# Who sends the weight loads: SyncE, or GpSimd from the ninth load on

### What is the reference?

```python
def swiglu_ffn(x, w_gate_up, w_down):
    g, u = jnp.split(x @ w_gate_up, 2, axis=-1)
    return (jax.nn.silu(g) * u) @ w_down

def reference(x, ...):
    y = swa_sink_attention(x, w_in, sinks, w_out)   # x @ w_in, window attention, @ w_out
    x = layer_norm(DEEPNORM_ALPHA * x + y, ln_g[0, 0], ln_b[0, 0])
    return layer_norm(DEEPNORM_ALPHA * x + swiglu_ffn(x, w_gate_up, w_down), ln_g[0, 1], ln_b[0, 1])
```

### Which lines change?

The loop that issues loads becomes a function that both SyncE and GpSimd call: SyncE for loads 0 to 7, GpSimd, after its bias tiles, for load 8 and all later ones (82 of 90), on its own queue, whose descriptors are made in software. The waits are the same. Loads of GpSimd count their landing on semaphores of their own.

```diff
--- before.py
+++ after.py
@@ -92,13 +92,16 @@
     GU_END = [END["gu", c] for c in range(FF_CHUNKS)]
     RAW = 16
     LOADS = loads_of(STREAM)
+
+    BY_SYNC = 8
     LOAD_OF = [n for n, load in enumerate(LOADS) for _ in range(load.count)]
 
+
     ARRIVED = {}
-    uses = [0] * RAW
+    uses = [[0] * RAW, [0] * RAW]
     for n, load in enumerate(LOADS):
-        uses[load.first % RAW] += 16
-        ARRIVED[n] = (load.first % RAW, uses[load.first % RAW])
+        uses[n >= BY_SYNC][load.first % RAW] += 16
+        ARRIVED[n] = (load.first % RAW, uses[n >= BY_SYNC][load.first % RAW])
 
     IN_FLIGHT = 8 * PIECE_COLS
 
@@ -198,6 +201,12 @@
         ps = ctx.enter_context(nc.psum_tensor("ps", [P, 8, BANK], F32))
 
         raw_in = [sem(f"raw_in{s}") for s in range(RAW)]
+        pool_raw_in = [sem(f"pool_raw_in{s}") for s in range(RAW)]
+
+        def landed(n):
+            place, count = ARRIVED[n]
+            return (raw_in if n < BY_SYNC else pool_raw_in)[place], count
+
         head_in = sem("head_in")
         xh_in = sem("xh_in")
         ln2_rows_in = sem("ln2_rows_in")
@@ -264,22 +273,24 @@
         def half(h):
             return lanes(h, T)
 
+        def load_weights(engine, some):
+            for n in some:
+                last = LOADS[n].first + LOADS[n].count - 1
+                if last == RAW - 1:
+
+                    engine.wait_ge(w_used, KV_END + 1)
+                if last >= RAW:
+                    engine.wait_ge(w_used, last - RAW + 1)
+                if landed_before(n) >= 0:
+                    engine.wait_ge(*landed(landed_before(n)))
+                at = LOADS[n].first % RAW * PIECE_COLS
+                engine.dma_start(ring[:, at:at + AT[n + 1] - AT[n]], source(n)).then_inc(landed(n)[0], 16)
+
         @block.sync
         def _(sp):
             sp.dma_start(head[:, :], head_rows).then_inc(head_in, 16)
             sp.dma_start(xh, x_halo).then_inc(xh_in, 16)
-            for n, load in enumerate(LOADS):
-                last = load.first + load.count - 1
-                if last == RAW - 1:
-
-                    sp.wait_ge(w_used, KV_END + 1)
-                if last >= RAW:
-                    sp.wait_ge(w_used, last - RAW + 1)
-                if landed_before(n) >= 0:
-                    place, count = ARRIVED[landed_before(n)]
-                    sp.wait_ge(raw_in[place], count)
-                at = load.first % RAW * PIECE_COLS
-                sp.dma_start(ring[:, at:at + AT[n + 1] - AT[n]], source(n)).then_inc(raw_in[load.first % RAW], 16)
+            load_weights(sp, range(BY_SYNC))
 
             for made, n in enumerate((1, 0)):
                 sp.wait_ge(out_made, made + 1)
@@ -319,6 +330,8 @@
                         pool.wait_ge(alpha_made, 1)
                     nc.gpsimd.tensor_scalar(bias[half(h), pair, :], dist[half(h), :], -SLOPE[2 * pair + h], None,
                                             ALU.mult).then_inc(bias_made, 1)
+
+            load_weights(pool, range(BY_SYNC, len(LOADS)))
 
             pool.wait_ge(ln2_made, SPREADS)
             pool.wait_ge(act_centered, 1)
@@ -730,8 +743,7 @@
                 if piece.kind == "e" and piece.chunk == piece.part == 0:
                     pe.wait_ge(hm_made, FF_CHUNKS)
                 if i == LOADS[LOAD_OF[i]].first:
-                    place, count = ARRIVED[LOAD_OF[i]]
-                    pe.wait_ge(raw_in[place], count)
+                    pe.wait_ge(*landed(LOAD_OF[i]))
                 if piece.kind == "kv":
                     step = kv_piece(i, piece)
                 elif piece.kind == "q":
```

### What did one profiled run look like?

How to read it: one execution, slowest core, us unless ns; L and a number is a source line. 1 busy time by engine, 2 the same in 40 slices (tenths; PEclk the granted TensorE clock), 3 DMA queues, 4 the chain that set the end, 5 groups by cost and what they waited for, 6 DMA issues and landing times.

```text
span 533.6 us, 4192 instructions; the slowest of 8 cores (531.0 to 533.6 us)
## 1 busy us (share of the span) xinstructions
PE 400.9 (75%) x1824; PEld 149.2 (28%) x1824; DVE 35.8 (7%) x115; ACT 32.4 (6%) x81; POOL 25.7 (5%) x47
## 2 busy tenths in 40 slices
PE   5799999997988685867657667666767677776594
PEld 1343334632322341312212213212212122221141
DVE  2001042303100000000000000000000000000003
ACT  0000031310010000000000000000000000000010
POOL 6830000000000000000000000000000000000000
PEclk9989899997788989898998998989899988898987
DMA  8999999999999999999999999999999999999992
GB/s 238 339 340 345 339 343 345 336 340 349 344 335 348 345 343 346 346 346 346 338 348 344 341 349 346 344 341 346 345 334 343 353 339 351 341 351 344 348 331 103
DMA packets 13705, 178.66 MB, mean 335 GB/s; under 512 B 1524, under 2 KB 1780, under 8 KB 3064
## 3 DMA queue, kind: packets, MB, share of 16 engines
q1 hardware_dynamic: 13536, 178.32, 97.2%
q10 hardware_dynamic: 152, 0.08, 0.1%
HBM read 177.87 MB, written 0.52 MB: 334 GB/s over the span
## 4 chain that ended last, share of the span: by engine, by line
DMA 92%; PE 6%; DVE 1%; issue 0%; SPq 0%; DVEq 0%
DMA raw<-in_w_rows 92%; PE ps L582 4%; PE ps L587 2%; PE ps L619 1%; DVE y_row L553 0%; DVE y_row L542 0%; DVEq L131 0%; PE ps L684 0%; SPq L270 0%; SPq L269 0%; SPq L280 0%; SPq L282 0%; DVE stats L487 0%; DVE meanvar L489 0%; DVE rstd L504 0%
## 5 line engine op out<-in xcount | busy, mean ns | idle before, releaser
L597 PE MATMUL ps<-raw,x1t 128*64 128x512 f32 x704 | 183.0, 668 | 76.6 <-DMA raw<-in_w_rows 75.9
L597 PEld LDWEIGHTS ps<-raw,x1t 128*64 128x64 f32 x704 | 54.3, 151 | 197.9 <-issue 111.4
L607 PE MATMUL ps<-raw,hm 128*64 128x384 f32 (+2 forms) x480 | 81.2, 483 | 33.9 <-DMA raw<-in_w_rows 33.8
L607 PEld LDWEIGHTS ps<-raw,hm 128*64 128x64 f32 x480 | 34.3, 144 | 86.5 <-issue 71.2
L597 PE MATMUL ps<-raw,head 128*64 128x512 f32 x128 | 31.6, 636 | 0.0
L607 PE MATMUL ps<-raw,o_cols 128*64 128x512 f32 x128 | 31.5, 631 | 0.0
L528 DVE TENSOR_TENSOR hm<-sg,ps 128x256 f32<-128x256 f32 x11 | 4.6, 421 | 372.5 <-ACT sg L392 372.5
L385 ACT ACTIVATE gu_rows<-ps 128x512 f32<-128x512 f32 x11 | 6.6, 597 | 320.6 <-PE ps L597 320.6
L325 POOL TENSOR_TENSOR y_row<-y_row,ln 128x384 f32<-128x384 f32 x1 | 1.0, 994 | 497.4 <-ACT y_row L417 497.4
L582 PE MATMUL ps<-raw 128*128 128x512 f32 x32 | 18.9, 747 | 5.9 <-DMA raw<-in_w_rows 5.9
L320 POOL TENSOR_SCALAR bias<-head 64x192 f32<-64x192 f32 x32 | 21.9, 684 | 5.5 <-DMA head<-in_head 2.9
(11 more groups left out here) (76 smaller groups left out, 111.4 us busy)
## 6 DMA issues: line engine op xcount, KB each, us to landing
raw<-in_w_rows SPq DMA_DIRECT2D x82, 2048.0 KB, 24.4
raw<-in_w_rows SPq DMA_DIRECT2D x4, 512.0 KB, 22.4
raw<-in_w_rows SPq DMA_DIRECT2D x2, 768.0 KB, 21.4
raw<-in_x_halo SPq DMA_DIRECT2D x1, 1024.0 KB, 8.8
head<-in_head SPq DMA_DIRECT2D x1, 632.0 KB, 6.1
raw<-in_w_rows SPq DMA_DIRECT2D x2, 256.0 KB, 22.6
out_rows<-y_row SPq DMA_DIRECT2D x1, 256.0 KB, 2.2
out_rows<-y_row SPq DMA_DIRECT2D x1, 192.0 KB, 2.1
```

The costliest lines, as they stand in the source:

```text
L597: step = nc.tensor.matmul(ps[half(h), bank, :], lhs(piece.part, b), slot[:, columns(2 * b + h)], start=first, stop=last)
L607: step = nc.tensor.matmul(ps[half(h), bank, 0:width], lhs, slot[:, cols], start=first, stop=last)
```

### How long did it take before?

| | us |
|---|---|
| median of 3 runs | 535.45 (535.44 to 536.38) |
| the profiled execution, its own time | 535.7 |
| its span on the slowest core (core 3) | 533.6 |
| spans of all cores | 531.0 to 533.6 |
| busy, of that span: TensorE matmul | 400.9 (75%) |
| VectorE / ScalarE / GpSimd busy | 35.8 / 32.4 / 25.7 |

### What did the forecast say?

The prediction took the kernel to be bound by its stream of weights through the DMA engines. Moving issues counted 0, the switch gained at most 0.3 us, small losses added half a microsecond: no change, 536.0 us, range 532.5 to 541.0.

### Did it help?

Run time went up by 0.55%.

The changed kernel takes 539.05 us (538.77 to 539.21) against 535.86 us (535.44 to 536.38) for the kernel before on the same chip: a ratio of 1.0055, 95% interval 1.004 to 1.0069. It is 3.2 us slower. The profiled execution took 539.05 us, its span on the slowest core (core 0) is 537.2 us.

The account below looks back on a forecast made before the run.

Parts of the forecast that it names:

- the one on the end: At the kernel's end, GpSimd was said to have only one multiply left after its last load; no cost was put on it.
- The stream: Weight loads through the DMA engines: packets with software-written descriptors run as fast, 0.61 us each; half a microsecond added for small losses.
- the strongest way to slower: Over about 490 us of weight loads, each packet costs 1% more for its descriptor fetch, giving 541 us; chance of slower 0.35.
- The issues: 82 of 90 load issues moved to GpSimd: even 7 us each is hidden under 18.3 us of queued work; term 0.
- The hand-over: Switch from SyncE's load 7 to GpSimd's load 8: load 8 goes out a few us earlier, gaining 0.3 us at most.

### Why the prediction's range held and its "no change" did not

The forecast was 536.0 us, no change, with a range of 532.5 to 541.0 us. The time was 539.05 us, in the range, but 0.55% slower (0.4 to 0.69%) and so not "no change". That it fell inside the range was luck: the upper bound was there for slower packets, and what cost time was something else.

**The main cause of the loss is GpSimd's drain in the barrier that ends the program.** A drain is an instruction that waits until an engine has finished its work; each engine makes one before the barrier. GpSimd's took 1.10 us when SyncE issued every load, almost all of it GpSimd's last multiply (0.99 us), and 7.82 us after GpSimd had issued 82 loads (software DMAs, as their descriptors are made in software). SyncE's wait at the barrier went from 0.2 us to between 3.0 and 3.4 us on the eight cores. The drain grows with the number of software DMAs: 1.19 us after 1, 4.47 us after 41, 7.82 us after 82, so 0.082 us each, (7.82 - 1.10) / 82. It was the same 4.47 us whether the 41 were the first or the last ones. With a drain added to the changed kernel behind GpSimd's last load, the final one fell to 1.09 to 1.49 us and the time was level with the kernel before (1.0001, 0.9985 to 1.0017). And with no software DMA at all, nine short multiplies that made GpSimd 7.3 us late at the end cost 0.56% (0.43 to 0.68%), where the changed kernel on the same chip cost 0.59% (0.45 to 0.73%). TensorE's clock is not the cause either: in those runs its mean granted value was 0.919 with the late multiplies and 0.921 in the kernel before. One result the drain does not explain: with 41 loads on GpSimd, the drain hidden and SyncE's wait at 0.2 us, the time was still 0.21% up (0.06 to 0.37%), and why is open.

**The step that failed** is the one on the end: GpSimd was said to have only one multiply left after its last load, and so to add nothing. That counted instructions with data and put the drain behind them at nothing. The trace of the kernel before had the slack to set a price against. On core 3 GpSimd's drain ended at 528.8 + 1.1 = 529.9 us and SyncE came to the barrier at 533.4 us: 3.5 us of slack, because SyncE must wait for the stores (3.5 to 4.0 us over the eight cores). A drain longer by 6.7 us therefore costs 6.7 - 3.5 = 3.2 us on that core and 2.7 us where the slack is 4.0; the measured time rose by 3.2 us. The length of that drain could not be read from the kernel before, which has no software DMA; that GpSimd has about 3.5 us of slack at the end and no more could.

**The stream** was said to stay as fast on the software queue, and it did: one DMA engine spent 46.5 us per MB before and 46.4 us on the software queue. So "packets as fast as before" was right, and the strongest way to slower that the prediction named, 1% on each packet, did not happen. The time went the way it warned of, by another mechanism.

**The issues** were hidden, as forecast. An issue on GpSimd took 0.53 us where 0.7 us had been supposed from its short multiplies (24.43 us for 32 of them is 0.76 us; nothing hangs on it) and 7 us allowed for:

```profile
L287 POOL DMA_DIRECT2D raw<-in_w_rows x82: 527/527/729, 42.0 to 503.7; - x82
L287 SPq DMA_DIRECT2D raw<-in_w_rows x8: 327/412/1262, 1.7 to 41.3; - x8
...
DMA to landing us min/median/max: 10.8/23.8/31.4
```

These are the issues of the changed kernel on core 0. In the kernel before an issue on SyncE took 0.33 us. Beside 18 us of work still queued, neither matters. The page "DMA: Bandwidth & Descriptors" of the Trainium skill, section "SWDGE vs HWDGE vs iDMA", says that setting up a DMA is faster by the hardware path than by the software one. The trace agrees on which is faster, 0.53 against 0.33 us an issue, and shows that here it is not what costs time.

**The hand-over** was forecast to let GpSimd's first load, load 8, go out a few us earlier than behind SyncE's load 7, for 0.3 us at most. That did not come. On core 0 load 8 followed load 7 by 0.7 us (42.0 and 41.3 us in the rows above), and in the kernel before by 0.4 us (43.1 and 42.7 us). GpSimd was done with its bias tiles at 29.2 us and then waited 12.8 us for an earlier load to land. The hand-over cost nothing that can be seen either: the changed kernel with the drain added keeps the whole hand-over, at a ratio of 1.0001, and with load 8 alone moved the ratio was 1.0000 (0.9984 to 1.0016).

### What carries over to other kernels?

Work that is hidden in mid-program can still have a bill at its end. Before moving DMAs to GpSimd's software queue, look at when its final drain ends and when the last engine comes to the barrier. Here the slack was 3.5 us and each software DMA added 0.082 us to the drain, so by this estimate the barrier takes the first 40 or so without a wait (3.5 / 0.082 = 43), and the other 40 cost 3.2 us. With 41 moved, the drain ended 0.1 us before SyncE came to the barrier on core 3. An explicit drain behind the last load takes the price off the final one, but it also waits for the loads in flight, 25.4 us here, and must end before GpSimd's next work is due. When a barrier wait names an engine that was long done, compare the drains of all engines.

### What did the runs show of the hardware that I had not expected?

GpSimd's drain has a price for each software DMA issued since the drain before it, 0.082 us, even when the last of them was issued over 240 us ago. It does not depend on their bytes: 41 DMAs with 73.40 MB and 41 with 85.99 MB both gave 4466 ns on core 3. A drain with loads in flight waits for them as well: placed behind the last issue it took 25.4 us and ended 4.6 us after the last load was there.

Two queues at work at once spread the landing times at the hand-over. In the changed kernel (core 0) the load that SyncE issued at 41.3 us was used only from 72.8 us; that fits the longest landing on this core, 31.4 us, while another load landed in 10.8 us. In the kernel before, the landings of core 0 took from 14.0 to 29.9 us. With the change of queue in mid-stream, loads 8 to 48 or 49 to 89 on GpSimd, the longest took 38.0 and 37.6 us. That SyncE's load took so long because it had to share the DMA engines with GpSimd's loads is an inference; the page "DMA: Bandwidth & Descriptors" of the Trainium skill, section "Queues, rings and completion order", says that each DMA engine goes round-robin between the queues it has work for, packet by packet, and these rows agree. TensorE stood still for 5.95 us before 72.8 us, and its granted clock was lower in that stretch. Core 0, 60 to 90 us, the kernel before and then the changed one (busy us of TensorE, its weight loads, VectorE, ScalarE and GpSimd with the number of instructions; TensorE's granted clock, DMA share, GB/s):

```profile
60.00:90.00 30.00, 29.21 (x142) 12.45 (x138) 8.86 (x39) 7.54 (x25) 0.00 (x0) 0.93 0.99 340
```

```profile
60.00:90.00 30.00, 24.05 (x98) 9.95 (x96) 7.89 (x35) 6.08 (x22) 3.15 (x6) 0.74 1.00 337
```

TensorE did 98 matmuls there instead of 142, at a clock of 0.74 instead of 0.93, and the DMA share was still full. The gap was made up later: the stream sets the pace and TensorE has some room (it was busy for 75% of the span before). In the mean of the eight cores it was done with its last matmuls 0.25 us later than before.
